# The last sums into x1 by accumulating DMAs, and x1 in two fp32r parts

## What was changed

The two loads per token tile from `ydram` into SBUF and GpSimd's additions are replaced by DMAs that GpSimd issues and that add what they read to x1 in SBUF: first the first half of `ydram` for all tiles, then the second half, each pair of tiles behind the landing of the pair's first half. ScalarE then copies x1 of a tile rounded to fp32r, GpSimd writes the rest as a second fp32r part, and TensorE multiplies both parts by an fp32r identity. The parts lie in buffers that are free by then. `lnr2`, the second norm's gain and bias, is loaded as before.

```diff
-        place = space(half, "moe_r", 21200, F32R)
+        place = space(half, "moe_r", 21208, F32R)
+        def x1_part(t, part):
+            return hT[:, part].rearrange("p k t -> p (k t)") if t == 0 else wr[:, 2 + t // 2, (1, 1, 0, 1)[t], part * D:(part + 1) * D]
+
+        identr = place(P)
...
             for j in range(4):
                 sp.wait_ge(s_wl, moe_unit(final, MU + j) - RING + 1)
                 load_down(E - 1, j, True)
-            sp.wait_ge(s_xgt, 2 * final + 2)
-            sp.wait_ge(s_first, 1)
-            for t in range(TT):
-                if t == 1:
-                    sp.wait_ge(s_hp, 2 * final + 4)
-                elif t == 2:
-                    sp.wait_ge(s_wl, moe_unit(final, MU))
-                sp.dma_start(first[t], ydram[t * P:(t + 1) * P, :]).then_inc(ld_y[t], 16)
-                sp.dma_start(second[t], ydram[T + t * P:T + (t + 1) * P, :]).then_inc(ld_y[t], 16)
-                if t == 2:
-                    sp.wait_ge(s_wl, moe_unit(final, MU + 1))
-                    for i, row in enumerate((ln2_g, ln2_b)):
-                        sp.dma_start(lnr2[:, i, :], row[0:1, :].broadcast_to([P, D])).then_inc(ld_ln, 16)
+            sp.wait_ge(s_wl, moe_unit(final, MU + 1))
+            for i, row in enumerate((ln2_g, ln2_b)):
+                sp.dma_start(lnr2[:, i, :], row[0:1, :].broadcast_to([P, D])).then_inc(ld_ln, 16)
             for t in range(TT - 1):
-                sp.wait_ge(s_sum, 2 * TT + t + 1)
+                sp.wait_ge(s_sum, t + 1)
                 sp.dma_start(out[0, t * P:(t + 1) * P, :], first[t]).then_inc(ld_out, 16)
             for n in range(2):
                 sp.wait_ge(s_done, n + 1)
...
             back_rows(1)
             pool.wait_ge(s_x1p, 2 * TT)
             pool.wait_ge(ld_sc, 16 * final)
-            pool.sem_inc(s_first, 1)
-            pool.wait_ge(s_wl, moe_unit(final + 1, 0) + 1)
             pool.sem_inc(s_ready, 1)
+            for a in range(2):
+                for t in range(TT):
+                    if a and t % 2 == 0:
+                        pool.wait_ge(ld_acc[t // 2], 32)
+                    pool.dma_start(x1[:, t, :], ydram[a * T + t * P:a * T + (t + 1) * P, :], accum_op=ALU.add).then_inc(ld_acc[t // 2], 16)
             for t in range(TT):
-                pool.wait_ge(ld_y[t], 48)
-                pool.tensor_tensor(x1[:, t, :], x1[:, t, :], first[t], ALU.add).then_inc(s_sum, 1)
-                pool.wait_ge(s_sum, 2 * t + 1)
-                pool.tensor_tensor(x1[:, t, :], x1[:, t, :], second[t], ALU.add).then_inc(s_sum, 1)
+                pool.wait_ge(s_x1h, t + 1)
+                pool.tensor_tensor(x1_part(t, 1), x1[:, t, :], x1_part(t, 0).bitcast(F32), ALU.subtract).then_inc(s_x1l, 1)
             for t in range(TT - 1):
                 pool.wait_ge(s_nrm, TT + t + 1)
                 pool.tensor_tensor(first[t], first[t], lnr2[:, 1, :], ALU.add).then_inc(s_sum, 1)
...
             moe(final, True)
             high(final + 1, 3)
+            def x1_high(t):
+
+                act.wait_ge(s_wu, moe_unit(final + 1, (0, 1, 2, 2)[t]))
+                act.wait_ge(ld_acc[t // 2], 64)
+                act.activation(x1_part(t, 0), x1[:, t, :], ACT.Identity).then_inc(s_x1h, 1)
+
+            x1_high(0)
             act.wait_ge(s_ye, final + 1)
             act.wait_ge(s_wu, moe_unit(final + 1, 1))
             act.activation(rows2[:, 0, :], yblk, ACT.Identity).then_inc(s_lasth, 1)
+            for t in range(1, TT):
+                x1_high(t)
             for t in range(TT):
                 act.wait_ge(s_var1, TT + t + 1)
                 act.activation(rstd[:, t:t + 1], mv[:, t, 1:2], ACT.Sqrt, bias=epsc).then_inc(s_sd1, 1)
...
                 dve.tensor_copy(tab[:, :, these, 0:4], tab[:, :, 0:E, 0:4])
                 op = dve.tensor_scalar(tab[:, :, these, 4], pm, float(-1 - P * r), None, ALU.add)
             op.then_inc(s_tab, 1)
+            link(dve.tensor_copy(identr, ident))
             dve.wait_ge(s_nblk, 1)
             final = dve.value_load(nblk_i[0:1, 1:2], min_val=E - 1, max_val=BLOCKS - 1)
             moe(1, False)
...
             def finish(t):
                 dve.wait_ge(s_var1, TT + t + 1)
-                dve.wait_ge(s_sum, 2 * t + 2)
                 link(dve.scalar_tensor_tensor(two(first[t]), ps[:, row_bank[t]:row_bank[t] + 2, :], mv[:, t, 0:1], two(lnr2[:, 0, :]), ALU.subtract, ALU.mult))
                 dve.wait_ge(s_sd1, TT + t + 1)
                 dve.reciprocal(rstd[:, t:t + 1], rstd[:, t:t + 1]).then_inc(s_shift, 1)
...
             moe(final, True)
             def rows_before(t):
-                pe.wait_ge(s_sum, 2 * t + 2)
+                pe.wait_ge(s_x1l, t + 1)
                 if t == 3:
                     pe.wait_ge(s_ye, final + 3)
                 for n in range(2):
-                    mm(bank(row_bank[t] + n), ident, x1[:, t, n * 512:(n + 1) * 512], start=True, stop=False)
+                    for part in range(2):
+                        mm(bank(row_bank[t] + n), identr, x1_part(t, part)[:, n * 512:(n + 1) * 512], start=(part == 0), stop=False)
             pe.wait_ge(s_hTl, 2 * final + 2)
             for j in range(4):
```

More of the change, by code:

```diff
@@ L201, in build @@
         first = [lnr[:, 0, :], lnr[:, 1, :], ring[4][:, 0:D], ring[5][:, 0:D]]
-        second = [xg, hid, ring[4][:, D:], ring[5][:, D:]]
         extra = place(4 * P).rearrange("p (t s) -> p t s", t=TT)
@@ L276, in build @@
         s_n, s_fold, s_var1, s_sd1, s_shift, s_nrm, s_sum, s_lasth, s_lastl, s_row, s_done = sems("s_n s_fold s_var1 s_sd1 s_shift s_nrm s_sum s_lasth s_lastl s_row s_done")
-        ld_zero, s_first, s_h2f, s_x1p, s_pool = sems("ld_zero s_first s_h2f s_x1p s_pool")
+        ld_zero, s_h2f, s_x1p, s_pool, s_x1h, s_x1l = sems("ld_zero s_h2f s_x1p s_pool s_x1h s_x1l")
         s_h2t, s_h2tc, s_lg, s_mx, s_ex, s_mask, s_pos, s_nblk = sems("s_h2t s_h2tc s_lg s_mx s_ex s_mask s_pos s_nblk")
@@ L295, in build @@
         ld_raw = [sem(f"ld_raw{i}") for i in range(2)]
+        ld_acc = [sem(f"ld_acc{i}") for i in range(2)]
         x_bank = lambda k: 1 + k % 6
```

## What the kernel has to compute

```python
y_blocks = y_blocks * buf_w[:, None].astype(h2.dtype)
return jnp.zeros_like(h2).at[buf_tok].add(y_blocks)
...
return ((xf - mu) * lax.rsqrt(var + LN_EPS) * g + b).astype(x.dtype)
```

## The kernel as it stood

| | |
|---|---|
| median of 3 runs | 1065.65 us |
| the profiled execution, its time and its span | 1064.86 us, 1063.1 us |
| TensorE busy, share of the span | 96% |
| 1032.5 to 1046.0 us: TensorE, VectorE, GpSimd busy | 13.39, 11.14, 13.34 us of 13.50 |
| 1046.0 to 1063.1 us: TensorE, VectorE, GpSimd busy | 10.10, 10.43, 10.32 us of 17.10 |
| GpSimd's eight additions to x1 | 1026.47 to 1049.36 us, 1.99 to 4.04 us each |

### Profiler output for the unedited kernel

How to read it: one execution, slowest core, us unless ns; L and a number is a source line. 1 busy time by engine, 2 the same in 40 slices (tenths; PEclk the granted TensorE clock), 3 DMA queues, 4 the chain that set the end, 5 groups by cost and what they waited for, 6 DMA issues and landing times.

```text
span 1063.1 us, 14886 instructions
## 1 busy us (share of the span) xinstructions
PE 1018.8 (96%) x4950; PEld 812.8 (76%) x4950; DVE 865.0 (81%) x956; ACT 618.7 (58%) x603; POOL 459.0 (43%) x298
## 2 busy tenths in 40 slices
PE   0899999999999999999999999999999999999997
PEld 0687787788778776864788888888888888888873
DVE  6578678678777776885799999999899989999986
ACT  0375552464355246432577777777777777777761
POOL 1535453554355454124433254234523452335567
PEclk9899999999999999999999999999999999999999
DMA  9526247226423826766799999999999999999991
GB/s 356 166 84 233 80 135 221 62 61 213 135 66 107 269 62 225 298 278 258 281 348 364 387 384 366 370 393 372 372 367 373 386 380 357 377 384 374 369 340 80
DMA packets 100600, 285.24 MB, mean 268 GB/s; under 512 B 9939, under 2 KB 51083, under 8 KB 83286
## 3 DMA queue, kind: packets, MB, share of 16 engines
q1 hardware_dynamic: 93888, 272.72, 70.0%
q0 software_dynamic: 4208, 7.66, 2.0%
q10 hardware_dynamic: 2470, 4.41, 1.1%
HBM read 276.60 MB, written 15.73 MB: 275 GB/s over the span
## 4 chain that ended last, share of the span: by engine, by line
PE 84%; issue 4%; DMA 4%; DVE 3%; POOL 2%; ACT 2%; SPq 1%; DVEq 0%; ACTq 0%; POOLq 0%
PE ps L1980 15%; PE ps L1984 15%; PE ps L1982 15%; PE ps L1626 5%; PE ps L1628 5%; PE ps L1627 5%; DMA both<-in_x 2%; PE ps L2001 2%; PE ps L1929 2%; PE ps L1931 2%; PE ps L1930 2%; PE ps L1973 1%; PE ps L1964 1%; PE ps L1720 1%; PE ps L1729 1%
## 5 line engine op out<-in xcount | busy, mean ns | idle before, releaser
L1351 DVE TENSOR_TENSOR moe_r<-moe,moe_r 128x2048 fp32r<-128x2048 f32 x180 | 412.2, 2310 | 46.3 <-ACT moe_r L929 44.6
L929 ACT ACTIVATE moe_r<-moe 128x2048 fp32r<-128x2048 f32 x180 | 344.7, 1928 | 122.8 <-PE ps L1984 117.5
L1980 PE MATMUL ps<-moe_r 128*128 128x512 f32 x720 | 210.6, 397 | 0.2 <-DVE moe_r L1351 0.2
L1982 PE MATMUL ps<-moe_r 128*128 128x512 f32 x720 | 205.4, 389 | 0.0
L1984 PE MATMUL ps<-moe_r 128*128 128x512 f32 x720 | 205.3, 389 | 0.0
L575 POOL TENSOR_TENSOR ssd_r<-ssd,ssd_r 128x1024 fp32r<-128x1024 f32 x50 | 122.1, 2444 | 139.3 <-ACT ssd_r L721 134.0
L1982 PEld LDWEIGHTS ps<-moe_r 128*128 128x128 f32 x720 | 135.2, 188 | 28.6
L1984 PEld LDWEIGHTS ps<-moe_r 128*128 128x128 f32 x720 | 135.2, 188 | 28.4
L1980 PEld LDWEIGHTS ps<-moe_r 128*128 128x128 f32 x720 | 131.9, 188 | 26.5 <-DVE moe_r L1351 0.9
L649 POOL DMA_INDIRECT ydram<-moe,moe_i x14 | 31.2, 2226 | 221.4 <-DVE moe L1469 221.4
L1626 PE MATMUL ps<-ssd_r 128*128 128x512 f32 x312 | 124.3, 398 | 0.3 <-POOL ssd_r L575 0.3
(11 more groups left out here) (313 smaller groups left out, 1456.3 us busy)
## 6 DMA issues: line engine op xcount, KB each, us to landing
moe<-in_moe_w_up SPq DMA_DIRECT2D x116, 1024.0 KB, 7.1
moe<-in_moe_w_down SPq DMA_DIRECT2D x64, 1024.0 KB, 8.2
ssd<-in_ssd_w_in SPq DMA_DIRECT2D x36, 512.0 KB, 3.9
ssd<-in_ada_w SPq DMA_DIRECT2D x30, 512.0 KB, 4.8
raw<-in_moe_w_up SPq DMA_DIRECT2D x12, 1024.0 KB, 7.8
ssd<-in_ssd_w_out SPq DMA_DIRECT2D x16, 512.0 KB, 4.8
ssd<-in_ada_w SPq DMA_DIRECT2D x4, 1024.0 KB, 14.1
ydram<-both ACTq DMA_DIRECT2D x2, 2048.0 KB, 11.3
```

The source lines that it names most:

```text
L929: act.activation(wr[:, part_slot(i), 0, :], ring[i % RING], ACT.Identity).then_inc(s_wh, 1)
L1351: dve.tensor_tensor(wr[:, part_slot(i), 1, :], ring[i % RING], wr[:, part_slot(i), 0, :].bitcast(F32), ALU.subtract).then_inc(s_wl, 1)
L1980: mm(to[i], xh, wh[i], start=start, stop=False)
L1982: mm(to[i], xh, wl[i], start=False, stop=False)
```

## Timing with the edit

Change in run time: +0.71%.

The changed kernel took 1071.11 us (median of 9 runs) where the kernel before took 1064.51 us in the runs beside it: ratio 1.0071, 95% interval 1.0058 to 1.0084. It is slower by some 7 us. The profiled execution has a span of 1069.2 us against 1063.1.

The account below looks back on a forecast made before the run. The prediction took TensorE to bound the end of the kernel: 1065.65 us less 3.2 for cheaper identity products, less 0.3 for GpSimd's additions, plus 0.3 of stall gives 1062.4 us, range 1060.2 to 1066.8 us.

Parts of the forecast that it names:

- a gain of 3.2 us from cheaper identity products: End of the kernel, TensorE: four groups of fp32 passes become fp32r products, 3.2 us less, all in the chain.
- 0.3 us from the end of GpSimd's additions: GpSimd's eight additions go; a weight split beside them took 4.11 us and held TensorE up; estimated gain 0.3 us.
- 0.3 us of stall: TensorE ahead of tile 0: the longer way through DMAs, copy and subtraction was counted as 0.3 us lost.
- 8 us at the rate of plain loads against 16 us at half of it: Six of eight transfers, 3.1 MB, ahead of tile 0: 8 us at 392 GB/s, 16 us at half, some 13 us available.
- The way to the slower side named in the forecast: Accumulating transfers at a third of 392 GB/s: tile 0 near 1042 us, end 1072 us; slower by over 0.3%: 0.13.
- That TensorE bounds the end: End of the kernel: per token tile two fp32 identity products, 1.72 us in the chain, beside fp32r products of 0.93.
- The gain of 0.79 us per group: Identity products of each token tile: four fp32r passes of 0.93 us replace fp32 passes of 1.72, giving back 0.79 us.
- VectorE did not become the limit: Per token tile at the end: VectorE needs some 3.1 us, TensorE still 3.6 us, so VectorE does not take over.
- The masks' end near 1018 us: GpSimd's selection masks ahead of the accumulations: done near 1018 us, when the accumulating transfers can start.
- the time near 1034.7 us at which TensorE wants the parts: Tile 0's identity products: TensorE was expected to want the parts from ScalarE and GpSimd near 1034.7 us.
- the 3 us behind the landing: Between tile 0's landing and its identity products: ScalarE's copy and GpSimd's subtraction, an estimated 3 us.

## Looking back

### Why the prediction missed

The forecast was 1062.4 us, a gain of 3.2 us from cheaper identity products and 0.3 us from the end of GpSimd's additions, less 0.3 us of stall. The kernel came out at 1071.11 us where the kernel before took 1064.51 us, slower by a ratio of 1.0071 (1.0058 to 1.0084).

The main cause is that a DMA that adds to its destination held the DMA engines twice as long as one that writes it: 22.0 us of all 16 engines for 4.2 MB against 11.0 us. Shown by one edit: with the same eight transfers writing instead of adding, TensorE's wait ahead of the identity products fell from 8.6 to 0.91 us and the kernel took 1065.31 us, ratio 1.0000 (0.9973 to 1.0027).

Point by point:

- The step that failed is the term of 0.3 us of stall, and in it the time of the six transfers that tile 0 needs. The forecast weighed 8 us at the rate of plain loads against 16 us at half of it, with some 13 us to spend. They took 21.5 us, tile 0 landed at 1039.3 us, and TensorE waited 8.6 us. Two things were mis-sized. The 392 GB/s was what the kernel before moved in that stretch, weight tiles above all, with the DMA share at 1.00, so it was not free for these transfers: they ran beside the last weight tiles and, to some 1037 us, beside the second norm's gain and bias. Even when they wrote instead of adding, the six took 12.3 us and not 8; how much of that is the sharing and how much the wait between their two rounds (first halves, then second halves) is not shown. With the addition they took 21.5 us.
- The way to the slower side named in the forecast, a landing near 1042 us and 1072 us in all, is the one that came. It put the adding transfers at a third of the plain rate; by the engines' time it was half, and beside the other transfers the six moved 3.1 MB in 21.5 us, 146 GB/s or 0.37 of 392.
- That TensorE bounds the end held only behind tile 0: ahead of tile 0 the landing bounded it.
- The gain of 0.79 us per group held for tiles 1 to 3. Their groups take 0.93 us in the chain instead of 1.72, and the stretch from the first tile's last products to the last tile's statistics shrank by 2.4 us, three times 0.79. Tile 0's group took 2.07 us and gave nothing back. VectorE did not become the limit: it sat idle for 0.4 to 0.5 us before the statistics of each of tiles 1 to 3.
- The 0.3 us from the end of GpSimd's additions was about right: from a mark at the end of the loop on, TensorE was done with the products ahead of tile 0's 0.4 us sooner.
- The masks' end near 1018 us (1017.2 measured), the time near 1034.7 us at which TensorE wants the parts (1034.0) and the 3 us behind the landing (1039.33 to 1042.61 us, 3.3 us) held. The parts behind the landing are not what lost the time: with TensorE multiplying x1 itself, without them, the kernel took 1071.52 us against 1071.11 with them.
- Two smaller terms were missing. After its wait TensorE was granted 0.50 of its clock from 1039.4 to 1044 us, and the stretch from tile 0's identity products to the `extra` products took 6.44 us, against 4.91 us with the transfers that write, where the wait was short: 1.5 us. And the end behind the last statistics grew from 6.97 to 7.45 us, and to 7.43 with the transfers that write: tiles now follow each other every 3.56 us instead of 4.36, so GpSimd finishes tile 2 for its store 0.8 us ahead of the last tile's stores instead of 1.6, and these take 2.5 us to land instead of 2.0. That the nearness of the stores is the reason was read from the traces only.
- An earlier start would not have mended it. With the first halves issued 12 us sooner, the weight tiles came late, TensorE waited 5.5 us for them, tile 0 itself landed 2.6 us later behind that mark, and the kernel took 1075.98 us: the engines had no room.

The Trainium skill, in "DMA: Bandwidth & Descriptors", section "Rules for kernel authors", says that an accumulating DMA reads its destination and writes it later. The doubled engine time agrees with that further read, though no run here separates the read from the addition.

### What to carry to other kernels

Price a DMA that adds by the engines' time and not by its bytes: here it cost twice a plain load, and on full DMA engines moving it 12 us earlier made the weight tiles late and its own landing no sooner. An operation taken off a busy compute engine can be free there and dear on the path that replaces it: follow the new chain (mask, issue, two rounds, copy, subtraction) to the instruction that needs the data, and compare it with the time that instruction comes up. When a wait in one engine's program stands ahead of work for another tile, it belongs to that tile's path too: with both halves of tiles 0 and 1 sent first, tile 0 landed 2.3 us sooner, but GpSimd's subtraction for it stood behind a wait for tiles 2 and 3 until 1042.3 us, and the kernel took 1076.4 us.

### What the runs showed that was not expected

- An accumulating transfer also costs GpSimd more to issue: four took 3.68 us on its timeline, four plain ones 2.25 us. The edit that takes the addition out takes this out with it, so its share in the later landing is not separated.
- An 8.6 us wait of TensorE was followed by a granted clock of 0.50 over 1039.4 to 1044 us. With transfers that write instead of adding, after a wait of 0.91 us, the first group took 1.18 us.
